# Decoder trunk layer: two more plain u/v tiles ahead of the paired projections, two q tiles kept in DRAM, the weight sums on VectorE

**Profiler page.** How to read it: one execution, slowest core, us unless ns; L and a number is a source line. 1 busy time by engine, 2 the same in 40 slices (tenths; PEclk the granted TensorE clock), 3 DMA queues, 4 the chain that set the end, 5 groups by cost and what they waited for, 6 DMA issues and landing times.

```text
span 1506.7 us, 26750 instructions
## 1 busy us (share of the span) xinstructions
PE 1468.8 (97%) x10893; PEld 1420.2 (94%) x10893; DVE 806.7 (54%) x1441; ACT 617.2 (41%) x1223; POOL 267.2 (18%) x261
## 2 busy tenths in 40 slices
PE   7799998999999999999999999999999999999998
PEld 6799998999999999997789999999999999999997
DVE  7835766112424438483778867556756683225323
ACT  6334655234533531244676333333333363235322
POOL 2222221000000015160002323322322210002000
PEclk9999999999999999999999999999999999999999
DMA  7112232522031126215644222232232475346341
GB/s 225 28 29 84 66 103 66 159 88 70 29 85 50 53 84 182 75 56 168 228 151 147 78 85 90 73 99 85 78 99 85 138 229 144 107 109 204 111 143 57
DMA packets 199342, 159.73 MB, mean 106 GB/s; under 512 B 14043, under 2 KB 180451, under 8 KB 199221
## 3 DMA queue, kind: packets, MB, share of 16 engines
q1 hardware_dynamic: 195328, 145.90, 32.1%
q0 software_dynamic: 2720, 7.89, 1.8%
q10 hardware_dynamic: 1172, 4.23, 0.7%
HBM read 128.13 MB, written 29.87 MB: 105 GB/s over the span
## 4 chain that ended last, share of the span: by engine, by line
PE 89%; DVE 5%; ACT 3%; issue 2%; DMA 1%; DVEq 0%; ACTq 0%
PE bank L958 6%; PE bank L1573 6%; PE bank L1574 6%; PE bank L1575 6%; PE bank L960 5%; PE bank L959 5%; PE psAB L1501 3%; PE bank L1501 3%; PE psAB L1503 3%; PE psAB L1502 3%; PE bank L1502 3%; PE bank L1503 3%; PE psT L954 3%; PE bankC L1503 2%; PE bankC L1501 2%; PE bankC L1502 2%
## 5 line engine op out<-in xcount | busy, mean ns | idle before, releaser
L1573 PE MATMUL bank<-a_hi,s_hi 128*128 128x258 f32 x704 | 200.2, 284 | 0.2 <-DVE s_lo L2818 0.2
L1575 PE MATMUL bank<-a_hi,s_lo 128*128 128x258 f32 x704 | 198.7, 282 | 0.0
L1574 PE MATMUL bank<-a_lo,s_hi 128*128 128x258 f32 x704 | 198.7, 282 | 0.0
L958 PE MATMUL bank<-h_hi,w_hi 128*128 128x344 f32 x464 | 155.0, 334 | 2.5 <-ACT g_pre L1644 2.2
L960 PE MATMUL bank<-h_hi,w_lo 128*128 128x344 f32 x464 | 148.9, 321 | 0.0
L959 PE MATMUL bank<-h_lo,w_hi 128*128 128x344 f32 x464 | 148.7, 320 | 0.0
L1573 PEld LDWEIGHTS bank<-a_hi,s_hi 128*128 128x128 f32 x704 | 133.0, 189 | 0.6 <-issue 0.5
L1574 PEld LDWEIGHTS bank<-a_lo,s_hi 128*128 128x128 f32 x704 | 133.5, 190 | 0.0
L1575 PEld LDWEIGHTS bank<-a_hi,s_lo 128*128 128x128 f32 x704 | 132.9, 189 | 0.0
L2065 ACT ACTIVATE s_hi<-raw 128x512 fp32r<-128x512 f32 x126 | 78.7, 627 | 108.2 <-PE psAB L1503 99.2
L2259 DVE TENSOR_TENSOR w_lo<-w_raw,w_hi 128x1024 fp32r<-128x1024 f32 x53 | 65.5, 1236 | 103.8 <-ACT w_hi L1614 102.5
(11 more groups left out here) (584 smaller groups left out, 4293.4 us busy)
## 6 DMA issues: line engine op xcount, KB each, us to landing
rawd<-in_w_down SPq DMA_DIRECT2D x32, 704.0 KB, 6.5
raw<-in_w_gate SPq DMA_DIRECT2D x26, 512.0 KB, 4.0
raw<-in_w_up SPq DMA_DIRECT2D x26, 512.0 KB, 5.3
w_raw<-in_w_in SPq DMA_DIRECT2D x24, 512.0 KB, 4.2
w_raw<-in_w_out SPq DMA_DIRECT2D x24, 512.0 KB, 3.8
a_raw<-a_rows SPq DMA_DIRECT2D x20, 516.0 KB, 6.6
a_rows<-ab SPq DMA_DIRECT2D x18, 516.0 KB, 2.7
sx_raw<-in_w_in SPq DMA_DIRECT2D x18, 512.0 KB, 5.3
```

Source lines behind the costliest of these rows:

```text
L958: mm(out[:, 0:TG], w_hi[par][:, ws], hi[:, k, tgc[tg]], start=first, stop=False)
L1573: mm(out, hi[:, k, :], xh[:, k, :], start=(kg == 0 and k == 0), stop=False)
L1574: mm(out, hi[:, k, :], xl[:, k, :], start=False, stop=False)
L1575: ins = mm(out, lo[:, k, :], xh[:, k, :], start=False, stop=(k0 + k == NF - 1))
```

**Timings so far.**

| what | before |
| --- | --- |
| time, median of 3 | 1511.63 us (1507.4 to 1512.68) |
| profiled execution, span | 1508.49 us, 1506.7 us |
| granted TensorE clock, mean | 0.994 |
| TensorE busy | 1468.8 us (97%) |
| VectorE busy | 806.7 us (54%) |
| ScalarE busy | 617.2 us (41%) |
| GpSimd busy | 267.2 us (18%) |
| chain that ended last | TensorE 89%, VectorE 5%, ScalarE 3% |

**Computes.**

```
h = rmsnorm(x);  z = h @ w_in
q, k, v, u, vs, ga, gb = split(z)           # 12 heads of 64 each for q, k, v; u and vs 512 wide
o_a = dilated window attention of q, k, v, three head groups (dilation 1, 4, 16)
vs  = layernorm(gelu(vs));  o_b = gelu(u) * (causal 128x128 mixing of vs, per chunk, + b)
m   = sigmoid(ga) * (o_a @ w_proj_attn) + sigmoid(gb) * (o_b @ w_proj_sg)
x   = x + rmsnorm(m @ w_out);  x = x + rmsnorm(SwiGLU(rmsnorm(x)))
outputs: x, the k/v rows, and vs of the sample rows (sg_v_sample)
```

**Change tried.** Two u/v tiles that were a pair become plain tiles 2 and 3, run after the first two and ahead of the pairs. Two q tiles (columns 1 and 2 of the first head pair) join the pairs, so that they are stored in DRAM and loaded back. One q tile stays plain. The first turning of v tiles moves behind the second half of the first projection unit, the others follow. In the layer norm, statistics, root and scaling come one block of a pair earlier against the mixing, and the whole begins a pair earlier. VectorE takes over the pairs' weight sums. The sg_v_sample store and the loads of the projection's weights change places around the reload.

```diff
-STAGES = [("uv", 2, 2), ("q0", 3, 3), ("pb", 4, 8), ...
+STAGES = [("uv", 4, 4), ("q0", 1, 1), ("pb", 4, 8), ...
-SX_UV = 3
-SX_TILES = [(0, 6), (0, 7), (0, 8), (0, 3), (0, 4), (0, 5), (1, 4), ...
+SX_UV = 2
+SX_TILES = [(0, 6), (0, 7), (0, 8), (0, 3), (0, 4), (0, 5), (0, 1), (0, 2), (1, 4), ...
-KV_AT = ({(0, 1): (4, 5, 6, 7), (1, 0): (8, 9)}, ...
+KV_AT = ({(1, 2): (0, 1, 2, 3), (3, 2): (4, 5, 6, 7), (5, 2): (8, 9)}, ...
...  SyncE
             reload(0, (6, 7, 8))
-            reload(0, (3, 4, 5))
-            for i in range(4):
-                u = U0["pb"] + i
-                load_w(u, u % 2, chunks(A["w_proj_sg"][0], 0, 4, 256 * i, 256), 4)
-                if i == 1:
+            reload(0, (3, 4, 5, 1, 2))
+            for i in range(2, 4):
+                load_pb(i)
+                if i == 2:
                     sp.wait_ge(ln_n, 9)
                     sp.dma_start(O["sg_v_sample"][0, :, 0, :], vt[0:NS, :]).then_inc(sgv_out, 16)
+            load_gb(0)
             store_kv(0)
...  TensorE
+            for tg in range(3):
+                pe.wait_ge(free[tg], 3)
+            for j in range(2):
+                unit(2 + j, 2 + j, j, 8, h_hi, h_lo)
...
-                        c, phase = divmod(8 * (s - SX_UV) + o, 5)
-                        if phase == 0:
+                        c, phase = divmod(8 * (s - SX_UV) + o - 1, 5)
+                        if phase == 0 and c <= 9:
                             if c:
                                 ln_mixing(c - 1)
...
-            for j in range(3):
-                u = U0["q0"] + j
-                unit(u, M0["q0"] + j, u % 2, 8, h_hi, h_lo, before=None if j else sx_banks_free)
+            unit(U0["q0"], M0["q0"], U0["q0"] % 2, 8, h_hi, h_lo, before=sx_banks_free)
             pe.wait_ge(lu_s, sx_act(SX - 1, "P1"))
-            kv_turns(0, (0, 1, 2, 3))
             pe.wait_ge(ln_lo, 9)
...
-                     after=None if i else lambda b, tg: kv_behind(0, (b, tg)))
+                     after=lambda b, tg, i=i: kv_behind(0, (2 * i + b, tg)))
...  ScalarE, in the loop over pairs s and blocks o
+                    if c >= 0 and phase == 2 and c < 9:
+                        ln_root(c)
                     sx_high(8 * s + o + SX_SLOTS)
...
-                        elif phase == 3 and c < 9:
-                            ln_root(c)
-                            if c < 8:
-                                gelus(c + 1)
+                    if c >= 0 and phase == 2 and c < 8:
+                        gelus(c + 1)
+                    elif phase == 3 and 1 <= c <= 9:
+                        ob_high(c - 1)
...  VectorE, ahead of the pairs
-            for name in ("S1", "S2", "S4 high"):
-                sa_sum(name)
+            sa_sum("S1")
+            sa_sum("S2")
+            lo_split(2, 0)
+            sa_sum("S4 high")
+            sa_low(0, "S2")
+            lo_split(3, 1)
+            sa_sum("S3")
+            sa_low(2, "S3")
+            sa_low(1, "S1")
+            sa_sum("S4")
+            sa_low(3, "S4")
+            sx_weight(0, 3)
+            sx_weight(0, 2)
             sx_low(0)
             sx_low(1)
-            sa_low(0, "S2")
+            sx_weight(0, 1)
...  VectorE, in the loop (sx_weight is one of the four sums that sx_weights and sx_in_place made on GpSimd)
+                    if o in (0, 3, 4, 7):
+                        sx_weight(s if o == 0 else s + 1, {0: 4, 3: 3, 4: 2, 7: 1}[o])
-                        elif phase == 2 and c < 9:
-                            ln_stats(c)
-                        elif phase == 3 and c < 9:
+                        if phase == 1:
+                            if c < 9:
+                                ln_stats(c)
+                            if 1 <= c <= 9:
+                                ln_gate(c - 1)
+                        elif phase == 2 and c < 9:
                             ln_scale(c)
```

More of the change, by code:

```diff
@@ L41 @@
 NEG = -1e30
-STAGES = [("uv", 2, 2), ("q0", 3, 3), ("pb", 4, 8), ("gb0", 4, 4), ("q1", 3, 3), ("gb1", 4, 4),
+STAGES = [("uv", 4, 4), ("q0", 1, 1), ("pb", 4, 8), ("gb0", 4, 4), ("q1", 3, 3), ("gb1", 4, 4),
           ("ga", 6, 6), ("pa", 2, 8), ("gc", 2, 2), ("wo", 24, 0)]
@@ L56 @@
 SX = 9
-SX_UV = 3
-SX_TILES = [(0, 6), (0, 7), (0, 8), (0, 3), (0, 4), (0, 5), (1, 4), (1, 5), (1, 3), (1, 6), (1, 7), (1, 8)]
+SX_UV = 2
+SX_TILES = [(0, 6), (0, 7), (0, 8), (0, 3), (0, 4), (0, 5), (0, 1), (0, 2), (1, 4), (1, 5), (1, 3), (1, 6), (1, 7), (1, 8)]
 SX_GROUPS = (("A11", "t0"), ("A12", "t1"), ("S2",), ("t2",), ("S3",), ("S1",), ("A22",), ("S4", "t3"))
@@ L64 @@
 SX_OUT = (64 * (SX - SX_UV), 32 * (SX - SX_UV))
-A_BEFORE = (96, 224, 0, 0, 0, 0)
+A_BEFORE = (96, 224, 96, 0, 0, 0)
 SX_FLAT = [x for group in SX_GROUPS for x in group]
@@ L205, in used_after @@
     return down_event((q - DOWN) // 6, 1, (q - DOWN) % 6)
-KV_AT = ({(0, 1): (4, 5, 6, 7), (1, 0): (8, 9)}, {(2, 1): (0, 1), (2, 2): (2, 3)})
+KV_AT = ({(1, 2): (0, 1, 2, 3), (3, 2): (4, 5, 6, 7), (5, 2): (8, 9)}, {(2, 1): (0, 1), (2, 2): (2, 3)})
 def rows_of(t):
@@ L536, in sx_to @@
             if s < SX_UV:
-                return uv[:, 2 + 2 * s + e, tgc[tg]]
+                return uv[:, 4 + 2 * s + e, tgc[tg]]
             out = stage[:, e, TG * tg:TG * tg + sx_cols(tg)]
@@ L692, in load_pair @@
                 if s == 1:
-                    sp.wait_ge(w_lo_s, 2)
+                    sp.wait_ge(w_lo_s, 4)
                 elif s >= 2:
@@ L697, in load_pair @@
                     if s < SX_UV:
-                        c0 = U_COL + P * (2 + 2 * s + e)
+                        c0 = U_COL + P * (4 + 2 * s + e)
                     else:
@@ L724, in reload @@
                     else:
+                        landed = a_in[2 if j < 3 else 1]
                         for tg in range(3):
@@ L727, in reload @@
                             sp.dma_start(qk[:, j, 0:SEQ].rearrange("p (r i) -> p r i", r=4)[:, :, TG // 4 * tg:TG // 4 * tg + n // 4],
-                                         src[:, TG * tg:TG * tg + n].rearrange("p (r i) -> p r i", r=4)).then_inc(a_in[1], 16)
+                                         src[:, TG * tg:TG * tg + n].rearrange("p (r i) -> p r i", r=4)).then_inc(landed, 16)
             def load_q(pair, j):
@@ L749, in store_kv, with load_pb, load_gb @@
                                 sp.dma_start(dst[first + r:first + 512:4, :], src[:, tile, :]).then_inc(kv_d, 16)
+            def load_pb(i):
+                u = U0["pb"] + i
+                load_w(u, u % 2, chunks(A["w_proj_sg"][0], 0, 4, 256 * i, 256), 4)
+            def load_gb(i):
+                u = U0["gb0"] + i
+                load_w(u, u % 2, chunks(w_in, 0, 8, GB_COL + P * i, P), 8)
             load_pair(0)
+            for u in (2, 3):
+                load_w(u, u % 2, chunks(w_in, 0, 8, U_COL + P * u, P), 8)
             load_pair(1)
@@ L761, in _ @@
                     load_q(0, 0)
-                    load_q(0, 1)
+                    load_pb(0)
                 else:
-                    load_q(0, 2)
+                    load_pb(1)
                 spill(s, 1, 0)
@@ L771, in _ @@
             reload(0, (6, 7, 8))
-            reload(0, (3, 4, 5))
-            for i in range(4):
-                u = U0["pb"] + i
-                load_w(u, u % 2, chunks(A["w_proj_sg"][0], 0, 4, 256 * i, 256), 4)
-                if i == 1:
+            reload(0, (3, 4, 5, 1, 2))
+            for i in range(2, 4):
+                load_pb(i)
+                if i == 2:
                     sp.wait_ge(ln_n, 9)
                     sp.dma_start(O["sg_v_sample"][0, :, 0, :], vt[0:NS, :]).then_inc(sgv_out, 16)
+            load_gb(0)
             store_kv(0)
-            for i in range(4):
-                u = U0["gb0"] + i
-                load_w(u, u % 2, chunks(w_in, 0, 8, GB_COL + P * i, P), 8)
+            for i in range(1, 4):
+                load_gb(i)
                 if i == 2:
@@ L1034, in sx_group @@
                 if s == 0:
[L1035 to L1038, removed]
+                    if name in ("A11", "S2", "S1"):
+                        pe.wait_ge(free[("A11", "S2", "S1").index(name)], 5)
                     elif name == "t0":
@@ L1238, in attention @@
                 pe.wait_ge(a_in[1], 112 * (pair + 1))
+                pe.wait_ge(a_in[2], 96)
                 scores(0)
@@ L1709, in sx_high @@
                 else:
-                    act.wait_ge(full[2], 1 if q < 2 else 2)
+                    act.wait_ge(full[2], 3 if q < 2 else 4)
                 if o in (2, 4, 5, 6):
@@ L1717, in _ @@
             first_copies(2, [0])
-            sx_high(0)
-            sx_high(1)
+            split_in(0, 2, 0, 0, 1)
             sa_high(0, "S2")
             first_copies(2, [1])
-            sx_high(2)
-            sx_high(3)
+            split_in(0, 2, 0, 1, 2)
             sa_high(1, "S1")
@@ L1728, in _, with uv_copy @@
             fn(wsT[:, :, :].rearrange("p g t -> p (g t)"), psT[0][:, :], ACT.Copy).then_inc(ws_c, 1)
+            def uv_copy(m, tg):
```

(60 more changed lines are left out.)

**Outcome.** The edit hardly moved the run time (+0.39%).

The changed kernel takes 1514.9 us (median of 9, 1512.2 to 1517.3) against 1508.2 us for the kernel before in the same runs: ratio 1.0039, 95% interval 1.0026 to 1.0052. It is slower by 0.4%. The profiled executions have spans of 1513.7 and 1506.7 us, 7.0 us apart.

What follows compares the result with a forecast made beforehand. It took TensorE, 97% busy, to bound the kernel. Its terms, 9.5 + 7 - 1.5 - 7.5, were summed with the small waits to 7.5 to 9 us gained: 1503 us, between 1495 and 1511.

Steps and rivals of the forecast that it cites:

- The first pair: Ahead of the first pair, TensorE's 8.5 us wait for VectorE's sums and the low clock go: 9.5 us gained.
- The 0.7 us for banks to come free: At the first pair: a remaining wait of about 0.7 us, taken off the gain there.
- The store behind the reload: Behind the pairs, ScalarE must await the v sample rows' store: about 6 us wait, 1.5 us lower clock.
- the six added pieces of the reload: Behind the pairs: six more strided pieces make the reload 5 to 8 us longer, ahead of the store.
- The layer norm: Around the mixing products: 4.5 us before them, 2.4 us at the last piece, about 10 us in all.
- The root a block earlier: In the layer norm: taking the root one block earlier should remove about 7 us of its cost.
- 1.5 us for the weight sums: In the pairs: VectorE takes four weight sums a pair, some 0.7 us each, while two thirds busy; 1.5 us lost.
- a clock dip in what the norm cost before: At the layer norm: a clock dip, counted with small waits in its cost of about 10 us in all.
- only waits before about 320 us can move: Whole kernel: the number of TensorE's products stays the same, so only its waits before about 320 us can change.
- the side it named for slower: Reload and store hold TensorE 15 us or more, added sums stall each pair a microsecond: about 1517 us; slower 0.07.

**Why the prediction was wrong.**

- **The main cause.** The change is slower because it made waits in three places that, with the low clock behind them, cost 18.3 us, and the first pair with the stretch ahead of it gained only 11.2 us. The store of the sample rows stands behind the longer reload: 7.7 us; with the store issued first the kernel took 1508.1 us instead of 1514.9. The load of the second gate_b tile stands behind the k/v stores, which moved some 28 us later: 5.0 us; with the load first it took 1511.7 us. And VectorE, with the weight sums and the layer norm's steps a block up, is late with the sums of the products, the additions that free the banks for TensorE's next products: 5.6 us; with the weight sums back on GpSimd it took 1510.8 us. Against the kernel before, timed beside each (1509.5 us there, 1508.2 us beside the changed kernel), these three gave back 0.51%, 0.35% and 0.36%, or 7.7, 5.3 and 5.4 us. With all three put right it took 1497.55 us, 0.8% faster than the kernel before.
- **The first pair: right.** The prediction gave 9.5 us for the end of the wait for the activation sums and of the low clock behind it (its terms, 8.5 and 1.9 less 0.7 us, add up to 9.7). The first pair went from 31.7 to 20.8 us, and the stretch ahead of it gained 0.3 us more. The 0.7 us for banks to come free does not show: the pair's first product follows the last plain one after 0.16 us.
- **The store behind the reload: right in mechanism, in size partly by luck.** The prediction had the store land 22 us behind the pairs and 7.5 us lost; it landed after 22.1 us, and 7.7 us were lost. But it priced the six added pieces of the reload at 5 to 8 us, and they held the queue 3.6 us longer (11.9 us for twelve, 8.3 us for six). The store landed 4.7 us after its issue, a time that the prediction does not name.
- **The layer norm: the step that failed.** "The root a block earlier should remove about 7", less 1.5 us for the weight sums, would have been a gain of 5.5 us; it was a loss of 5.6 us. The waits for the scaled rows did go away, but they only moved: the same work of VectorE, now in denser blocks, came ahead of the sums that TensorE's next product waits for. Even with the weight sums on GpSimd, TensorE waited 9.0 us in the pairs after the first with the norm's steps at the new places and 9.8 us at the old ones, so the move by itself took away under 1 us of waiting, not 7. The weight sums were priced by their busy time, as if each of the two edits could be costed by itself; on VectorE they lengthened the pairs by 6.5 us at the new places (30.5 against 24.0 us over undisturbed pairs) and by nothing that shows at the old ones (26.6 against 26.5 us). VectorE was busy 72% of 145 to 245 us after the change, 68% before. The mean didn't tell; a stretch of 9 us of VectorE's work between two sums of products, for which TensorE waited 4.0 us, did.
- **The clock among the pairs: left out.** The waits among the eight later pairs grew by 1.8 us only, from 9.8 to 11.6 us. At least 2.2 us more of the 5.6 us came from low clock behind them: in 20 us each from 125, 205 and 245 us the granted clock was 0.91, 0.91 and 0.83, and 1.00, 1.00 and 0.95 before (0.96 from 265 us). The prediction counted a clock dip in what the norm cost before, and none behind the new stalls.
- **The late load: left out of the sum.** The prediction said that only waits before about 320 us can move. It looked at what the moved tiles do to the reload and not at what waits for the turned k and v tiles further on. The turning moved behind later half units, the k/v stores with it, and they stood ahead of a load in the same queue. TensorE waited 4.2 us behind the first scores of 358 us; with the clock behind it 5.0 us, nowhere in the sum.
- **The size.** With a gain of 11.2 us, -7.7 and -5.6 and -5.0 us the profiled spans differ by +7.1 us; 7.0 us measured between them, 6.7 us between the medians. By its sum the prediction's 1503 us starts from 1511.6 us, the median of three runs; beside the changed kernel the one before took 1508.2 us. The 1503 us and the upper bound of 1511 us lacked the late load and had the wrong sign for the norm. The measured ratio lies within 0.5%, to which it gave 0.40; the side it named for slower, a store that holds TensorE for 15 us with a stall in each pair, wasn't needed.
- **The clock behind the store's wait.** Behind the 5.5 us without a product TensorE's products start 0.29 us apart until 314.3 us, and 0.16 us apart from there; the granted clock of 308 to 310 us is 0.50. These are the levels of 1.2 and 2.4 GHz, so the wait costs some 2 us more than its 5.5 us (15 products, 0.13 us each), about the 7.7 us that the stretch lost. The Trainium skill's page "TensorE: Matmul & The Clock Gate", section "Part 1: The HAM clock gate (the "warmup" mystery)", says that the gate passes half or all of the pulses and nothing between; the trace agrees, the clock of 0.83 over 300 to 320 us being a mean of the two.

From the first score to the end the profiles that keep the late load took between 1156.0 and 1159.5 us, and the length of that wait (4.2 to 4.9 us) is only some of the spread. The clock goes with the rest: in the 20 us around the wait it was 0.91 in the changed kernel (1156.0 us), and 0.83 with the weight sums on GpSimd (1158.3 us) and with the norm at its old places (1158.8 us); with the store first (1159.5 us) it was 0.91 there and 0.91 once more over 605 to 625 us, where the changed kernel had 1.00. Why it stays low for longer in one profile than in another stays open. Each stretch and each excess is read from one profile, and arrangements that are alike in the pairs differ there by up to 1.6 us.

**What to carry to other kernels.**

When work that stands between a store and its waiter is moved away, read the queue in order: what is issued ahead of that store, and of each load behind it, decides when it lands; a small transfer that somebody waits for belongs ahead of the bulk ones. Don't price two edits that load the same in-order engine apart: count what it must do between one thing that the critical engine waits for and the next, not its busy share. And where a step is moved earlier to end a wait, look which other result of the same engine now comes later. Count the low clock behind a wait too: here it made 2 us more of a wait of 5.5 us.

**What the runs showed of the hardware.**

Issuing is not free: 26 stores of 64 KB kept SyncE's queue from 345.56 to 357.8 us, 0.47 us each, and the load behind them could not start. The Trainium skill's page "DMA: Bandwidth & Descriptors", section "Issuing engines are not separate DMA queues", calls the time to initiate a DMA usually small beside the DMA itself. For one store the trace bears that out in part (0.47 us, and 1.7 us in the median from issue to landing); 26 in a row held a load back, and that decided 5 us.

The same weight sum of 512 columns takes GpSimd 1.29 us and VectorE 0.69 us. With the sums on GpSimd the low halves on VectorE (`sx_lo`) take 757 ns in the mean and some 1.57 us, without them 688 ns. Yet at the norm's new places the kernel with the sums on GpSimd is the faster one, 1510.8 us against 1514.9.
